# Memory keys, memory values and halo in ten pieces inside the past tiles; loads reordered, products on zeros first

## The chip, the cores and the metric

The program runs on 8 cores of one Trainium2 chip, four on each of two dies, with no traffic between the cores. Its time is the device time of the slowest core in microseconds. Each core has a TensorE (PE), a VectorE (DVE), a ScalarE (ACT), a GpSimd (POOL), a SyncE (SP) that here issues all DMAs, and 16 DMA engines.

## What is computed

One layer over 4096 frames of width 1024. After an RMSNorm one projection feeds three head groups: gated linear attention with a state carried over chunks of 64 frames, attention in a window of 128 frames with partial rotary, and cross-attention into 256 memory tokens. Each is gated, one output projection joins them, a last norm closes.

```python
h = rms_norm(x, g_norm[l]); proj = h @ w_in[l]
(gq, gk, gv, gz, g_lr, sq, sk, sv, sz, xq, xz) = jnp.split(proj, split_idx, axis=-1)
log_a = jax.nn.log_sigmoid(g_lr @ w_a2[l] + b_a[l]) / GLA_TAU
o_g = rms_norm(gla_chunk_causal(gq * GLA_DK ** -0.5, gk, gv, log_a), g_gla[l]) * jax.nn.silu(gz)
o_s = swa_with_sinks(partial_rope(sq, positions), partial_rope(sk, positions), sv, sinks[l]) * jax.nn.silu(sz)
# keys and values of the memory: rms_norm(mem, g_mem) @ w_mem_kv
o_x = memory_cross_attention(xq, mem, g_mem[l], w_mem_kv[l]) * jax.nn.silu(xz)
x = x + jnp.concatenate([o_g, o_s, o_x], axis=-1) @ w_out[l]
```

## The kernel before

Each core owns 512 frames, four tiles of 128 rows. The state ahead of its first frame it builds itself from earlier frames: the loop of **past tiles**, i = 0 to 14 (`NEAR` = 15; more follow only if a flag says that the decay has not faded). The kernel has four stages: start (past tile 0, the memory, the halo), loop of past tiles 1 to 14, tile 0's projections with the last weight splits, and the four own tiles with the output.

The order of work on an engine is the order in which the code of its block is written; semaphores alone tie the engines together. Nothing schedules it anew.

A past tile on PE is: `past_sum` of the tile before, in four parts (24 float16 products into the state), `past_lrT` (a transpose of the low-rank columns), `past_z`, half of the next tile's `past_project` (4 float32 products of 272 columns; the trace counts each float32 product as two instructions), `past_cum`, and `past_project_rest`. Around it: DVE takes the low-rank columns out (`past_low_rank`, tile p_lr), ACT computes three functions (`past_log`), DVE `past_la`, PE `past_cum`, ACT `past_decay`, DVE three steps of `past_kdec`, whose last lets the next `past_sum` start.

Beside this, ACT and DVE turn seven groups of weights (KVL, SQ, GQK, XQZ, GV, GZ, SZ) into float16 pairs. A group has a raw load of 2 MB (KVL 1.1 MB) into one of four rooms, three sums of magnitudes on ACT (`magnitudes`), a scale (`group_bound`, `group_top`, `group_scale`), a high half (`split_high`, 5 blocks on ACT and 3 on DVE) and a low half (`split_low`, 8 blocks on DVE). A group takes three past tiles (`divmod(i, 3)`). ACT's place in tile i is `split_beside(i, slot)`: slot 0 between key and log, slot 1 between the next tile's square and `past_decay(i)`.

Ahead of the loop, PE does the memory keys (16 float32 products of 256 columns), the halo (8 of 272: key and value of the 128 frames ahead of the core's own), the transposes of the memory's row scales, and the memory values (16 of 256). `HALO_*` and `MEM_*` are counts of semaphores for the steps of both.

SP issues the loads in the written order too. `past_load(i)` brings tile i by rows and waits for the low half of tile i-2 (`xlo`); `past_load_turned(i)` brings it transposed and waits for the projection of tile i-2. Tile 0 of the own frames waits in x_in.

Of the kernel before, what the change touches and what calls it, by code (L numbers as in the profile page):

```python
# [22 lines left out]
P = 128  # L23
# [58 lines left out]
PARTS = 3  # L82

# [41 lines left out]
def build_kernel(nc, x, mem, pos, g_rows_in, w_groups, w_a2_b, g_gla, sinks, w_mem, w_out, g_final, x_past, x_past_t,  # L125
                 mem_t, w_past, core_masks, out):
    ctx = ExitStack()
    with ctx:
# [49 lines left out]
        small = sb("small", [P, 288])  # L178
# [3 lines left out]
        def column(n):  # L182
            used[0] += n
            assert used[0] <= 288
            return small[:, used[0] - n:used[0]]
# [26 lines left out]
        far_flag = column(1).bitcast(I32)  # L212
        p_lr = sb("p_lr", [P, GLA_LR])
# [54 lines left out]
        mem_in = W[:, GOFF[GZ]:GOFF[GZ] + 2 * D].rearrange("p (b d) -> p b d", b=MB)  # L268
# [41 lines left out]
        def xT_landed(i):  # L310
            return 16 * (i // 2 + 1 if i < NEAR else i - NEAR + 1)
# [30 lines left out]

        def past_ps(i):
            return (proj[0], turn[1])[i % 2][:, 0:PAST_COLS]
# [9 lines left out]
        halo_ps = kv_ps[:, 0:GCOLS[KVL]]  # L354
# [15 lines left out]
        def read_out(name, n, lag=0):  # L370
# [8 lines left out]
            mem_in_s memT_in gn_in past_top_s wa2_pos_in  # L379
# [28 lines left out]
        HALO_XT, HALO_PS, HALO_KV, HALO_ROPE_T, HALO_ROPE, HALO_K2, HALO_V, HALO_KT_PS, HALO_KT = (int(n) for n in np.cumsum([1, 1, 1, 4, 2, 1, 1, 1, 1]))  # L408

        MEM_TOP, MEM_MEAN, MEM_RS, MEM_KEYS = (int(n) for n in np.cumsum([KD, MB, MB, 2]))  # L410
        MEM_SQUARE, MEM_RS_ALL, MEM_VALUES = (int(n) for n in np.cumsum([MB, 1, MB]))
        MEM_KEYS_PS, MEM_RS_PS, MEM_VALUES_PS = (int(n) for n in np.cumsum([2, 1, MB]))
# [3 lines left out]

        proj_ps = [sem(f"proj_ps{g}") for g in range(NG)]
# [32 lines left out]
        def _(sp):  # L450
# [26 lines left out]
            past_load_turned(0)  # L477
# [3 lines left out]
            past_load(0)  # L481
            sp.dma_start(wa2[0:GLA_LR + 1, :], w_a2_b).then_inc(s["wa2_pos_in"], 16)
            sp.dma_start(pos_in, pos).then_inc(s["wa2_pos_in"], 16)
# [3 lines left out]
            past_load(1)  # L487
            sp.dma_start(mem_in, mem.rearrange("(b p) d -> p b d", p=P)).then_inc(s["mem_in_s"], 16)
            raw_load(KVL)
            sp.dma_start(mem_w[:, :, XA_W:2 * XA_W], w_mem[:, :, XA_W:2 * XA_W]).then_inc(memw_in[1], 16)  # L490
            for dst, source in ((gg, g_gla), (sink_b[:], sinks.partition_broadcast(P)), (masks, core_masks)):
                sp.dma_start(dst, source).then_inc(memw_in[1], 16)  # L492

            sp.wait_ge(s["halo"], HALO_XT)
            past_load_turned(2)
            raw_load(SQ)
            past_load(2)

            sp.wait_ge(s["halo"], HALO_PS)
            sp.dma_start(x_in[:, 0, :], x[0:P, :]).then_inc(x_in_s[0], 16)  # L500
            raw_load(GQK)

            for i in range(3, NEAR):
                past_load_turned(i)
                past_load(i)
                if i == 7:
                    split_through(sp, KVL)
                    raw_load(XQZ)
                if i == 10:
                    split_through(sp, SQ)  # L510
                    raw_load(GV)
                if i == 12:
# [49 lines left out]
        def _(pool):  # L562
            g = nc.gpsimd
            g.memset(ident[:], 0.0).then_inc(s["misc_set"], 1)
# [3 lines left out]
            g.memset(minus_half, -0.5).then_inc(s["misc_set"], 1)  # L568
            g.memset(w_parts[:, :, PARTS:PARTS + 1], 1e-20).then_inc(s["misc_set"], 1)
# [4 lines left out]
            g.memset(state[:], 0.0).then_inc(s["misc_set"], 1)  # L574
# [1803 lines left out]
```

## Time and profile before

| | us |
|---|---|
| median of 3 runs | 418.46 (416.77 to 418.61) |
| the profiled execution, its time | 418.75 |
| its span, slowest core (core 0) | 417.0 |
| spans of the eight cores | 412.9 to 417.0 |
| busy on core 0: PE, DVE, ACT, POOL | 385.5, 268.5, 217.4, 50.2 |

The time of an execution is 1.75 us more than the span of its slowest core, which is counted from the first to the last instruction. Times below are those of core 0, from the start of its span. The past tiles begin at 46.77 us and end at 161.24 us.

### The profile page before, as it was taken

Reading aid. Unit: us, or ns where it says so; the run is one execution under the profiler, and the core shown is the slowest. Engines: PE = TensorE matmul, PEld = TensorE weight load, DVE = VectorE, ACT = ScalarE, POOL = GpSimd, SP = SyncE. Lnnn points to the kernel's source line nnn. Section 1 sums busy time; section 2 is a strip of 40 time slices with the busy share of each in tenths; the row PEclk is TensorE's granted clock in tenths of the full one; section 3 lists DMA queues with packets and bytes.
Section 4 is the critical chain, followed back from the end, with each engine's and each line's share of the span. In section 5 each row is a group of like instructions: output and inputs, shape, how many; then the busy total and the mean of one; then the engine's idle time right before and its main releaser. Section 6 shows DMA issues by size and latency. Waiting matters only on the chain.

```text
span 417.0 us, 7036 instructions; the slowest of 8 cores (412.9 to 417.0 us)
## 1 busy us (share of the span) xinstructions
PE 385.5 (92%) x2509; PEld 241.2 (58%) x2509; DVE 268.5 (64%) x677; ACT 217.4 (52%) x388; POOL 50.2 (12%) x118
## 2 busy tenths in 40 slices
PE   0988989999999899999999999999999999998993
PEld 0666767777677666565555556455654555455531
DVE  0781366887878688587727825674558478984542
ACT  1156287887779878674166743632243473632110
POOL 4111012112101210011020101110110100012000
PEclk9998999999999999999999999999999999999998
DMA  7999953395667522203023230000058021001102
GB/s 172 309 296 295 323 183 101 108 321 178 204 252 260 194 85 122 97 11 126 27 101 103 101 102 2 2 0 2 2 201 303 1 103 50 2 2 50 52 3 97
DMA packets 12202, 51.53 MB, mean 124 GB/s; under 512 B 1777, under 2 KB 3842, under 8 KB 10114
## 3 DMA queue, kind: packets, MB, share of 16 engines
q1 hardware_dynamic: 12162, 51.03, 36.4%
q8 instruction: 22, 0.36, 0.4%
q14 instruction: 18, 0.15, 0.1%
HBM read 48.92 MB, written 2.10 MB: 122 GB/s over the span
## 4 chain that ended last, share of the span: by engine, by line
PE 73%; DVE 8%; issue 6%; SPq 6%; DMA 2%; ACT 2%; DVEq 0%; POOLq 0%; POOL 0%; ACTq 0%
PE proj L1880 49%; PE score L1880 10%; PE turn L1880 4%; PE decay_ps L1880 3%; DMA small<-core_masks 2%; SPq L492 2%; PE kv_ps L1880 2%; SPq L461 2%; DVE W L1216 1%; PE turn L2257 1%; PE score L2102 1%; PE turn L1889 1%; ACT decay L854 1%; DVE decay L1341 1%; PE turn L2279 1%
## 5 line engine op out<-in xcount | busy, mean ns | idle before, releaser
L1880 PE MATMUL proj<-W,hT_hi 128*128 128x512 f16 (+1 forms) x448 | 125.7, 365 | 0.0
L1880 PE MATMUL proj<-W,hT_lo 128*128 128x512 f16 (+1 forms) x224 | 81.7, 365 | 0.0
L1880 PEld LDWEIGHTS proj<-W,hT_hi 128*128 128x128 f16 x448 | 42.3, 98 | 44.6 <-issue 3.1
L1880 PE MATMUL proj<-w_pk,hT_hi 128*128 128x272 f32 x128 | 33.7, 410 | 10.3 <-DVE w_pk L1387 10.3
L1880 PEld LDWEIGHTS proj<-W,hT_lo 128*128 128x128 f16 x224 | 21.9, 98 | 23.2
L1880 PEld LDWEIGHTS proj<-w_pk,hT_hi 128*128 128x128 f32 x128 | 24.8, 200 | 15.2 <-issue 10.3
L1880 PE MATMUL turn<-w_pk,hT_lo 128*128 128x272 f32 x112 | 28.1, 394 | 0.0
L623 POOL TENSOR_TENSOR small<-small 128x1 f32<-128x1 f32 x15 | 12.7, 850 | 123.0 <-DVE small L1285 123.0
L1880 PE MATMUL proj<-W 128*128 128x512 f16 x120 | 26.6, 379 | 0.0
L1216 DVE SCALAR_TENSOR_TENSOR W<-scratch,small,W 128x512 f16<-128x512 f32 (+1 forms) x40 | 25.8, 685 | 0.0
L1880 PE MATMUL score<-gqk,W 128*128 128x256 f16 x168 | 22.5, 273 | 1.2 <-issue 0.9
L881 ACT ACTIVATE tanh_z<-proj,small 128x512 f32<-128x512 f32 (+1 forms) x12 | 7.4, 616 | 31.0 <-PE proj L1880 30.8
L1361 DVE SCALAR_TENSOR_TENSOR gates<-tanh_z,proj 128x512 f32<-128x512 f32 (+1 forms) x12 | 7.2, 599 | 24.9 <-ACT tanh_z L881 24.9
L1880 PEld LDWEIGHTS turn<-w_pk,hT_lo 128*128 128x128 f32 x112 | 20.5, 190 | 4.0 <-issue 0.3
L812 ACT ACTIVATE tanh_z<-gates 128x1024 f16<-128x1024 f32 x15 | 15.6, 1043 | 11.6 <-DMA gates<-x_past 11.6
L790 ACT ACTIVATE W<-scratch,small 128x1365 f32<-128x1365 f32 (+3 forms) x15 | 19.8, 1318 | 0.5
L1880 PEld LDWEIGHTS proj<-W 128*128 128x128 f16 x120 | 11.5, 98 | 13.8 <-issue 0.6
L1880 PEld LDWEIGHTS score<-gqk,W 128*128 128x128 f16 x168 | 15.2, 98 | 7.1 <-DVE gqk L1345 4.2
L803 ACT ACTIVATE W<-scratch,small 128x512 f16<-128x512 f32 (+1 forms) x25 | 15.5, 670 | 6.4 <-DVE small L1194 6.4
L997 ACT ACTIVATE x_hi<-W 128x512 f16<-128x512 f32 x8 | 5.0, 626 | 25.6 <-DVE W L1627 19.9
L1880 PE MATMUL score<-W 128*128 128x256 f32 x64 | 16.1, 413 | 2.3 <-DMA small<-core_masks 2.0
L1880 PE MATMUL proj<-W,w_pk 128*128 128x512 f32 x40 | 17.9, 597 | 0.0
(327 smaller groups left out, 742.5 us busy)
## 6 DMA issues: line engine op xcount, KB each, us to landing
scratch<-w_group SPq DMA_DIRECT2D x4, 2048.0 KB, 11.1
gates<-x_past SPq DMA_DIRECT2D x15, 512.0 KB, 5.4
w_pk<-w_out SPq DMA_DIRECT2D x5, 1024.0 KB, 4.9
hT_hi<-x_past_t SPq DMA_DIRECT2D x8, 512.0 KB, 4.3
W<-w_group SPq DMA_DIRECT2D x2, 2048.0 KB, 14.7
W<-w_out SPq DMA_DIRECT2D x2, 2048.0 KB, 8.5
hT_lo<-x_past_t SPq DMA_DIRECT2D x7, 512.0 KB, 7.2
W<-w_mem SPq DMA_DIRECT2D x2, 1024.0 KB, 16.9
```

Source lines behind the costliest of these rows:

```text
L461: sp.dma_start(x_p[b], x_past[i]).then_inc(x_past_in[b], 16)
L492: sp.dma_start(dst, source).then_inc(memw_in[1], 16)
L623: g.tensor_tensor(p_rs[:, i % 2:i % 2 + 1], p_ms[:, i % 2:i % 2 + 1], minus_half[:, 0:1], ALU.pow)\
L790: a.activation(junk, raw_rooms[RAW[g][0]][:, begin:end], ACT.Abs, scale=g_top, accum_out=w_parts[:, g, part:part + 1]).then_inc(s["w_sum_s ...
L803: a.activation(w_hi(g)[:, k, :], raw(g)[:, k, :], ACT.Copy, scale=block_scale(g, k))\
L812: a.activation(square_junk, x_p[i % 2], ACT.Square, accum_out=p_ss[:, i % 2:i % 2 + 1])\
L854: a.activation(decay[:], cum_ps, ACT.Exp).then_inc(q["dec"], 1)
L881: a.activation(tanh_z[:, 0:width], ps[:, cols], ACT.Tanh, scale=unscale_half[:, g:g + 1])\
L997: a.activation(y_junk[:, cols], y[t][:, cols], ACT.Square, scale=D ** -0.5, accum_out=y_ss[:, 2 * t + h:2 * t + h + 1]).then_inc(s["y_ss"], 1)
L1216: v.scalar_tensor_tensor(out=w_lo(g)[:, k, :], in0=raw(g)[:, k, :], scalar=block_scale(g, k), in1=w_hi(g)[:, k, :], op0=ALU.mult, op1=ALU. ...
L1361: v.scalar_tensor_tensor(out=gates[:, n.p, at:at + width], in0=tanh_z[:, 0:width], scalar=1.0, in1=ps[:, cols], op0=ALU.add, op1=ALU.mult) ...
L1880: return t_.matmul(o, lhsT=l, rhs=r, start=first, stop=last)
```

## The change

- PE first runs `WARM_UP` = 9 products of 256 columns on the zeroed state, once POOL has set it (POOL sets it first now, and eight constants for the rotary angles).
- The first loads are split: half of w_pk, half of tile 0 transposed, tile 0, the other halves. Then come tiles 1, the raw KVL, tile 2, a second copy of tile 0 (into x_in, for the halo), tile 3, and between the tiles the memory. The raw SQ follows tile 3 and the memory's rows; the second half of the memory's weights and the small loads come in i = 5. XQZ, GV and GZ are issued one tile later; GZ now waits for the last memory piece.
- The scaling of w_pk goes from DVE to ACT. The rotary angles go to DVE's start, and the eight products for them become one.
- The memory keys become four pieces of 8 products of 128 columns, in i = 4 to 7, the values four in i = 8 to 11, the halo two in i = 1 and 2 (its low-rank columns are no longer computed). A piece lies on PE between the first half of `past_project(i + 1)` and `past_cum(i)`, in the unused columns' bank of tile i. What prepares and reads them goes into the same tiles on ACT and DVE.
- `past_low_rank(i + 1)` now stands ahead of `past_nearer(i)` and `group_scale`.
- The weight groups shift by one tile (`divmod(i - 1, 3)`): the first one's sums lie partly ahead of the loop, and the last blocks of XQZ and GV are left for the time behind it.

The core of the diff:

```diff
+            past_load_turned(1)
+            past_load(1)
+            raw_load(KVL)
+            past_load_turned(2)
+            sp.dma_start(x_in[:, 0, :], x_past_t[0]).then_inc(x_in_s[0], 16)
+            past_load(2)
+            past_load_turned(3)
             sp.dma_start(memT, mem_t).then_inc(s["memT_in"], 16)
+            past_load(3)
+            sp.dma_start(mem_in, mem.rearrange("(b p) d -> p b d", p=P)).then_inc(s["mem_in_s"], 16)
+            raw_load(SQ)
+            past_load_turned(4)
             sp.dma_start(mem_w[:, :, 0:XA_W], w_mem[:, :, 0:XA_W]).then_inc(memw_in[0], 16)
...
+            for k in range(KD):
+                act.wait_ge(wpk_in[k * 2 // KD], 16)
+                a.activation(w_pk[:, k, :], w_pk[:, k, :], ACT.Copy, scale=gn[:, k:k + 1]).then_inc(s["wpk_s"], 1)
...
-                g, phase = divmod(i, 3)
+                g, phase = divmod(i - 1, 3)
                 if phase == 0:
                     if slot == 0:
                         magnitudes(g, 2)
-                    else:
+                    elif g:
                         split_high(g - 1, 4, HIGH_A)
...
-            split_high(GV, 2, HIGH_A)
-            for part in range(1, PARTS):
+            split_high(GV, 0, HIGH_A)
+            for part in range(PARTS):
                 magnitudes(GZ, part)
...
-            split_low(GV, (6, 7, 0, 1, 2, 3, 4))
+            split_low(XQZ, (4,))
+            split_high(GV)
+            split_low(GV, (5, 6, 7, 0, 1, 2, 3, 4))
...
+                for k in range(KD):
+                    if i < VALUES_AT:
+                        ins = mm(beside_ps(i), mem_w[:, k, part * P:(part + 1) * P], memT[:, k, b * P:(b + 1) * P], k == 0, k == KD - 1)
...
                 if i + 1 < NEAR:
                     past_project(i + 1)
+                beside(i)
                 past_cum(i)
```

PE, from the row behind the first past tiles' products to the second tile of the loop, before: the memory (score<-W, and decay_ps<-ident) and the halo (kv_ps<-scratch) stand ahead of the first `past_sum` (score<-gqk,x_in).

```order
L1880 MATMUL score<-W 128x256 x8
L1880 MATMUL proj<-la,after 128x256
L1880 MATMUL score<-W 128x256 x8
L1880 MATMUL kv_ps<-scratch,x_in 128x272 x8
L1939 MATMUL decay_ps<-ident,memT_k_hi 128x128 x2
L1880 MATMUL score<-W 128x256 x16
L1880 MATMUL score<-gqk,x_in 128x256 x6
```

The same place now, and one tile with a piece of the memory (turn<-W); line numbers are those of the changed file.

```order
L1914 MATMUL proj<-la,after 128x256
L1914 MATMUL turn<-w_pk,hT_lo 128x272 x4
L1914 MATMUL score<-gqk,x_in 128x256 x6
...
L1914 MATMUL proj<-w_pk,hT_hi 128x272 x4
L1914 MATMUL turn<-W 128x128 x8
L1914 MATMUL proj<-la,after 128x256
L1914 MATMUL proj<-w_pk,hT_hi 128x272 x4
```

The first `past_sum` follows the projection of tile 1 at once, and each piece stands between the two halves of a projection.

ACT in past tile 2, now: W,small<-scratch,small is the first sum of magnitudes of SQ, which waits for SQ's raw load; decay<-proj is `past_decay(2)`, and x_hi,small<-W the squares of the memory's rows.

```order
L862 ACTIVATE gqk<-proj,small 128x256
L833 ACTIVATE W<-scratch,small 128x272 x2
L870 ACTIVATE la_e<-proj 128x256
L872 ACTIVATE la_e<-la_e 128x256
L874 ACTIVATE la_e<-la_e 128x256
L842 ACTIVATE tanh_z,small<-gates 128x1024
L820 ACTIVATE W,small<-scratch,small 128x1365
L881 ACTIVATE decay<-proj 128x256
L851 ACTIVATE W<-gates,small 128x1024
L796 ACTIVATE qkv<-proj,small 128x128
L787 ACTIVATE x_hi,small<-W 128x1024 x2
```

Before, that sum stood in tile 1, at the same place ahead of that tile's decay.

DVE behind the loop, before (the three rows on small 1x1 set the flag, L1216 is `split_low` of GV) and now:

```order
L1504 CAST small<-small 1x1
L1216 SCALAR_TENSOR_TENSOR W<-scratch,small,W 128x512 x7
L1508 COPY kT_first<-turn 128x2x64
```

```order
L1534 CAST small<-small 1x1
L1241 SCALAR_TENSOR_TENSOR W<-scratch,small,W 128x512
L1231 TENSOR_SCALAR W<-scratch,small 128x512 x3
L1241 SCALAR_TENSOR_TENSOR W<-scratch,small,W 128x512 x8
L1540 COPY kT_first<-turn 128x2x64
```

The first of the new rows is the last low block of XQZ, for which the raw load of SZ waits.

## Rows read from the trace of the kernel before

**Rows 1.** Stretches: length, busy us of each engine (instructions), PEclk, DMA share, GB/s.

```profile
46.77:161.24 114.47, 108.10 (x638) 80.40 (x639) 89.79 (x240) 88.93 (x160) 16.61 (x33) 1.00 0.58 197
0.00:46.77 46.77, 31.36 (x120) 24.27 (x121) 20.13 (x73) 17.58 (x31) 8.91 (x30) 0.96 0.91 275
161.24:417.00 255.76, 246.06 (x1753) 136.57 (x1752) 158.62 (x364) 110.85 (x198) 24.70 (x55) 0.99 0.17 63
```

**Rows 2.** Timeline of PE before the loop: start, us, instruction, count [idle before, releaser].

```profile
10.29 5.77 PE L1880 MATMUL proj<-w_pk,hT_hi 128*128 128x272 f32 x16 [10.29 <-DVE w_pk L1387]
...
37.37 8.83 PE L1880 MATMUL score<-W 128*128 128x256 f32 x32 [2.05 <-DMA small<-core_masks]
46.77 0.83 PE L1880 MATMUL score<-gqk,x_in 128*128 128x256 f16 x6 [0.57 <-ACT mem_v L773]
```

**Rows 3.** The same values on core 1, and core 0's stretch with the lower clock.

```profile
35.37 7.17 PE L1880 MATMUL score<-W 128*128 128x256 f32 x32 [1.32 <-DVE memT_k L1277]
```

```profile
38.00:40.00 2.00, 2.00 (x7) 1.53 (x6) 0.00 (x0) 1.21 (x3) 0.00 (x0) 0.50 0.89 272
```

**Rows 4.** Start: timeline of DVE, ACT and POOL.

```profile
12.39 2.42 DVE L1391 TENSOR_REDUCE small<-w_pk 128x1 f32<-128x2176 f32 x1
```

```profile
12.56 1.06 ACT L812 ACTIVATE tanh_z<-gates 128x1024 f16<-128x1024 f32 x1 [10.48 <-DMA gates<-x_past]
...
33.59 1.28 ACT L858 ACT_TABLE_LOAD   x1
```

```profile
18.78 1.10 POOL L633 TENSOR_TENSOR small<-small 128x1 f32<-128x1 f32 x1 [3.27 <-DVE small L1401]
```

**Rows 5.** SP's issue of the raw SQ, and its time from issue to landing.

```profile
28.63 0.64 SPq L452 DMA_DIRECT2D scratch<-w_group  x1
```

```profile
scratch<-w_group SPq DMA_DIRECT2D x1, 2048.0 KB, 16.3
```

**Rows 6.** Groups of PE and of weight loads by form: busy, mean ns of one.

```profile
L1880 PE MATMUL score<-W 128*128 128x256 f32 x64 | 16.1, 413 | 2.3 <-DMA small<-core_masks 2.0 <-DMA W<-w_mem 0.3
...
L1880 PEld LDWEIGHTS score<-W 128*128 128x128 f32 x64 | 13.1, 208 | 5.0 <-DVE memT_k L1277 2.3 <-DVE W L1258 0.7
```

**Rows 7.** Timeline of PE: 64 float32 instructions of 128 columns, and eight float32 transposes.

```profile
183.77 6.06 PE L1880 MATMUL score<-scratch,w_pk 128*64 128x128 f32 x64
...
280.08 1.04 PE L2257 MATMUL turn<-ident,scratch 128*128 128x128 f32 x8
```

**Rows 8.** Loop: first sums on PE in tiles 2, 3 and 14, and PE's largest wait.

```profile
56.81 0.83 PE L1880 MATMUL score<-gqk,W 128*128 128x256 f16 x6 [0.28 <-DVE gqk L1345]
...
64.51 0.83 PE L1880 MATMUL score<-gqk,W 128*128 128x256 f16 x6
...
155.80 0.83 PE L1880 MATMUL score<-gqk,W 128*128 128x256 f16 x6
```

```profile
PE turn L1975 <- DVE p_lr L1302: 4.2, 6, 1.1
```

**Rows 9.** Tile 1 of the loop: ACT's sum of magnitudes, DVE's last step of kdec.

```profile
53.73 1.42 ACT L790 ACTIVATE W<-scratch,small 128x1365 f32<-128x1365 f32 x1
```

```profile
56.33 0.42 DVE L1345 TENSOR_TENSOR gqk<-decay,gqk 128x256 f16<-128x256 f32 x1
```

**Rows 10.** Behind the loop: the raw SZ (issue, landing), DVE's bound of SZ, PE's top of SZ, second tile's x_lo and transposes.

```profile
152.31 0.33 SPq L452 DMA_DIRECT2D scratch<-w_group  x1
```

```profile
scratch<-w_group SPq DMA_DIRECT2D x1, 2048.0 KB, 7.9
```

```profile
174.70 0.16 DVE L1183 TENSOR_REDUCE small<-small 128x1 f32<-128x4 f32 x1 [4.28 <-issue]
...
191.99 1.28 DVE L1161 SCALAR_TENSOR_TENSOR x_lo<-x_in,small,x_hi 128x1024 f16<-128x1024 f32 x1
```

```profile
178.38 0.27 PE L1913 MATMUL turn<-ident,small 128*128 128x128 f32 x1
...
194.95 0.61 PE L1889 MATMUL turn<-ident,x_hi 128*128 128x128 f16 x8
```

More of the change, by code:

```diff
@@ L654, in _ @@
             for i in range(NEAR):
+                if i == KEYS_AT - 1:
+                    for b in range(MB):
+                        memory_pow(b)
                 if i + 1 < NEAR:
@@ L657, in _ @@
                     past_key_scale(i + 1)
-                if i == 0:
-                    for b in range(MB):
-                        memory_pow(b)
-                if i == 2:
+                if i == HALO_AT + 2:
                     halo_rope()
@@ L898, in _ @@
             exp_ln_table()
-            memory_row_scales()
-            for part in range(PARTS):
-                magnitudes(KVL, part)
-            act.wait_ge(s["halo"], HALO_PS)
-            act.wait_ge(past["rs"], 1)
-            a.activation(qkv[:, 1, SWA_W:SWA_W + GCOLS[KVL]], halo_ps, ACT.Copy, scale=p_rs[:, 0:1])\
-                .then_inc(s["halo"], 1)
-            memory_values()
+            past_square(0)
+            past_high(0)
+            past_log(0)
+            past_square(1)
+            past_key(0)
+            past_decay(0)
+            past_high(1)
+            for part in range(PARTS - 1):
+                magnitudes(KVL, part)
             def split_beside(i, slot):
-                g, phase = divmod(i, 3)
+                g, phase = divmod(i - 1, 3)
                 if phase == 0:
@@ L1392, in _ @@
             past_mean(0)
+            dve.wait_ge(s["misc_set"], SET)
+            dve.wait_ge(past["rs"], 1)
+            v.tensor_copy(halo_rs, p_rs[:, 0:1]).then_inc(s["halo"], 1)
             past_low_rank(0)
@@ L1418, in _ @@
-            for j in range(ROPE_HALF):
-                step(v.tensor_scalar(ang[:, :, j:j + 1], posf.unsqueeze(2), float(inv[j]), None, ALU.mult))
-            for scale, bits, count in ((4096.0, 7, 6), (1.0, 11, 4)):
-                step(v.tensor_scalar(turns_i, ang, float(1.0 / (2.0 * np.pi * scale)), None, ALU.mult))
-                step(v.tensor_copy(turns_f, turns_i))
-                for part in two_pi_parts(scale, bits, count):
-                    step(v.scalar_tensor_tensor(out=ang, in0=turns_f, scalar=-part, in1=ang, op0=ALU.mult,
-                                                op1=ALU.add))
@@ L1488, in _ @@
                 past_kdec(i)
+                if i == VALUES_AT + 4:
+                    memory_tops()
+                if phase == 0:
+                    group_top(g)
+                if not last_near:
+                    past_low_rank(i + 1)
                 past_nearer(i)
@@ new lines, in halo_piece, with beside @@
+            def halo_piece(i):
+                part = i - HALO_AT
+                if i == HALO_AT:
+                    pe.wait_ge(s["halo"], HALO_XT)
+                    wait_raw(pe, KVL)
+                for k in range(KD):
+                    ins = mm(beside_ps(i), halo_xT[:, k * P:(k + 1) * P], halo_w[:, k, part * SWA_KVW:(part + 1) * SWA_KVW],
+                             k == 0, k == KD - 1)
+                ins.then_inc(s["halo"], 1)
+            def beside(i):
+                halo, memory = HALO_AT <= i < HALO_AT + 2, KEYS_AT <= i < VALUES_AT + 4
+                if halo or memory:
+                    pe.wait_ge(past["k"], i + 1)
+                    pe.wait_ge(past["lr"], i + 1)
+                    (halo_piece if halo else memory_piece)(i)
```

334 lines of the change are left out of this document (175 added, 159 removed).

## The prediction, made before the changed kernel was run

> **What bounds the kernel now.** I read the stretches first, then the timelines of each engine in the start and behind the loop, then the groups by form. In the loop and behind it PE works 108.1 of 114.5 us and 246.1 of 255.8 us; ahead of the loop it works only 31.4 of 46.8 us, while the DMA engines are 91% busy [rows 1]. So the start is where something can be won. There PE stands still until 10.29 us, works on past tile 0, then through memory keys and halo, waits 2.05 us for the last small load, does the values from 37.37 on, and reaches the first `past_sum` at 46.77 us [rows 2]. The loop needs none of this: it needs only the past tiles. But a busy queue of loads says that the start cannot simply be cut: what the loop reads has to land.
>
> **Taken away ahead of the loop.** Everything between the projection of tile 1 and 46.77. The new first `past_sum` I place at 24.5 us, step by step. The scaled w_pk, tile 0 and its turned form are 2.2 MB, as before, and the last of them landed at 12.56, when ACT's square began [rows 4]; in the new order the second half of w_pk lands a little ahead of that, at about 11.7, and ACT scales its four blocks in some 0.45 us each, to 13.5. Then DVE takes the maximum over w_pk (2.42 us [rows 4], to 15.9); ACT reloads its table (1.28 us [rows 4]) and squares tile 0, to 16.4. Low-rank columns and the decay's chain follow at the old distances, the scale of the keys with GpSimd's 1.10 us [rows 4], the last step of kdec ends at about 24.4. The old kernel began that maximum at 12.39, so moving the scaling to ACT costs a good microsecond; the angles, which lay in DVE's way for some 6 us ahead of the first kdec, give back more. Bounds: 23 to 27 us. The start is thus 22.3 us shorter.
>
> **The products on zeros.** The first 16 instructions of PE, of 272 columns, took 5.77 us [rows 2]; by core 1's 7.17 us for 32 of 256 columns [rows 3] they should take 3.8: PE began slowly. Nine products are 18 instructions of 256 columns; even at twice 0.22 us each they end at about 9 us, just as the first blocks of w_pk are scaled, so they cost nothing. What they can give is at most 2.0 us, and it goes to a projection for which DVE and ACT are not ready before 17.5 us. I count zero.
>
> **Put into the loop.** Ten pieces of 8 float32 products of 128 columns. Such a product is not in the trace. Nearest from below: 32 products of 128 columns with a 64-wide stationary side take 5.99 us from start to the next start, 0.19 us each [rows 7]; the old keys and values, with 256 columns, took 7.17 us per 32 instructions where the clock stayed up [rows 3], that is 0.22 us an instruction, and half the columns make 0.11. Eight float32 transposes of a 128-wide stationary side took 0.11 us each too [rows 7]. So a piece is 16 x 0.11 = 1.75 us and the ten are 17.5 us, with 0.2 for the transposes of the row scales. From above: a float32 weight load of 128 columns is recorded at 0.208 us [rows 6]. It hides behind 256 columns. If it cannot hide behind 128, an instruction takes up to 0.21 us and a piece 3.4 us. I take 1.75, since the transposes load the same width in 0.11 us.
> The Trainium skill (TensorE: Matmul & The Clock Gate, sections "LDWEIGHTS (loading the stationary operand)" and "Back-to-back issue gap") gives a load as columns / 1.2 ns, 107 ns for 128 columns, and says that the spacing of products is set by load and product both; it speaks against narrow pieces. By that rule, if the two did not overlap, an instruction would be an estimated 0.21 us as well.
>
> **The first tiles wait for loads.** This is the step that I trust to decide the size. SP issued the raw SQ as its twelfth large load at 28.63 and it landed 16.3 us later, at 44.9 [rows 5]. By the shapes, 11.1 MB had then been asked for up to and with SQ. In the new order the loads up to and with SQ are other ones (four past tiles more or less whole, only half the memory's), and they are again 11.1 MB. The queue is busy from the start in both, and SQ is again behind it: it is issued only after tile 1's low half, at about 27.5. So I let it land at 44.9 again; earlier by 3 us if the small descriptors of the old order had held it up, later by 1 us for a gap while SP waits for tile 0's low half.
> Who waits: in the new order ACT sums SQ's magnitudes in tile 2, ahead of `past_decay(2)`. Tile 1 of the loop takes 24.5 to 34.1 (7.7 us as between two first sums [rows 8], 1.75 for the halo piece, 0.15 slack), and PE has done its own work of tile 2 by 43.5. From the start of such a sum of magnitudes to the next tile's first product 3.1 us passed before (53.73 to 56.81 [rows 8, 9]). So tile 3 begins at 44.9 + 3.1 = 48.0, after PE has stood for 4.5 us. In the old kernel PE fell to the lower clock after its 2.05 us of waiting: 0.50 was granted from 38 to 40 us (1.2 of 2.4 GHz), and the values took 8.83 us against 7.17 on core 1 [rows 2, 3]. I add these 1.7 us once.
>
> **The rest of the loop.** Tile 3, without a piece: 7.7 + 1.7 = 9.4, to 57.4. Tiles 4 to 11: 7.7 + 1.75 + 0.05 = 9.5 each, 76.0, and 0.2, to 133.6. Tiles 12 and 13: 7.8 each, to 149.2. Tile 14 to the own tile: 5.4 as before (155.80 to 161.24 [rows 8, 1]), to 154.6. The waits of PE for the low-rank columns, 4.2 us in six tiles [rows 8], are gone in this sum, because `past_low_rank` no longer stands behind the scale of a group. The memory's work on ACT and DVE, some 5 us on each over ten tiles, has room: both were busy for 89 and 90 of 114 us [rows 1], and the new tiles are 1.75 us longer. Its cover is PE's own length; in a tile without a piece it would cost its full price. The loop ends at 154.6 instead of 161.24: 6.6 us earlier.
>
> **Behind the loop something is lost.** ACT has 3 more high blocks-worth of GV and one sum more, about 2.9 us, DVE the last block of XQZ and four of GV, 2.7 us. The raw load of SZ, issued at 152.31, 9 us ahead of the loop's end, landing 7.9 us later [rows 10], now waits for XQZ's last low half, about 3.6 us behind the loop's end: it lands at +11.5. Three sums of 1.6 us make +16.4, and DVE's bound of SZ, before at 174.70 = +13.5 [rows 10], comes at +16.6, 3.1 us later. PE's turn of it stood at 178.38 = +17.1 [rows 10] and just escapes. But the chain from this bound runs on over DVE and ACT to the second tile's x_lo, which ended at 193.27, 1.7 us before PE's transposes at 194.95 [rows 10]. Moved by 3.1 it makes PE wait about 1.5 us. Bounds 0 to 4.
>
> **Sum.** -6.6 + 1.5 = -5.1 us. The profiled execution took 418.75 us, 0.3 more than the median of 418.46, so I forecast **413.7 us**.
>
> **Rivals.**
> (a) The loads come sooner than I think, or the sum in tile 2 finds them there: no wait of 4.5 us, no fall of the clock, no loss behind the loop. Then 48.0 becomes 43.6, and 413.7 - 4.4 - 1.7 - 1.5 = 406.1 us. For it: the new loads of the tiles have fewer short rows. Against: the queue is 91% busy.
> (b) **Slower: the weight load decides a narrow product.** Place: each of the ten pieces on PE. Price: up to 1.65 us a piece, and the first two lie ahead of the wait for SQ, so eight count: 13 us at the full 0.208 us, 427 us; halfway, at 0.16 us, 420.1. It turns to slower than before from about 0.15 us an instruction. For it the recorded 0.208 us; against it the transposes.
> (c) The queue of loads keeps biting: 8 MB follow SQ up to tile 6, at about 0.3 MB per us another 26 us, to about 70, and tile 6 is wanted at about 67. With the small loads between, tiles 5 to 7 lose 3 to 6 us more: 417 to 420 us.
> (d) It does not take effect: the pieces fill no gap, since each stands ahead of a `past_cum` that waits for DVE anyway, and the loop gets longer by all that the start lost: 418.5 us.
>
> **Chances.** Forecast 0.53 (410 to 416.4), (a) 0.15, (b) 0.14, (c) 0.13, (d) 0.05. A measurement of this kernel tells about 0.5% from no change, 416.4 to 420.5. Faster are (a) and all but 0.02 of the forecast: 0.66. Within 0.5% are that 0.02, (d), 0.10 of (c) and 0.02 of (b), its mild end: 0.19. Slower is the rest of (b) and (c): 0.15. The range that leaves out 2 in 10, the full price of (b) and the best of (a), is 408 to 421.
>
> **What would show it.** The first `past_sum` at 24.5 us; the decay of tile 2 behind a load that lands at 45 and a gap of 4 to 5 us on PE ahead of tile 3, with a granted clock of 0.5 behind it; 16 instructions of a piece in 1.75 us; tiles of 9.5 us; the loop's end at 154.6; SZ issued behind the loop and PE's transposes of the second tile waiting. Wrong it is if a piece takes over 2.5 us, if PE waits for loads after tile 3, or if a new wait shows in each tile.

## The result, and the profile after

| | before | after |
|---|---|---|
| median, us | 418.07 (416.77 to 418.61, 4 executions) | 455.13 (454.55 to 455.54, 4 executions) |
| ratio, with its 95% interval | | 1.0895 (1.0847 to 1.0942) |
| span of the slowest core, profiled | 417.0 | 453.3 (core 3) |
| spans of cores 0, 1, 4, 5 | 417.0, 412.9, 415.7, 416.6 | 423.7, 420.4, 419.3, 424.2 |
| spans of cores 2, 3, 6, 7 | 414.9, 416.0, 415.7, 414.5 | 450.6, 453.3, 451.9, 449.8 |

The forecast was 413.7 us, with a range of 408 to 421 and 0.66 for faster. The kernel became 9% slower. The first thing to read is the list of cores of the profile after: span, and mean granted clock.

```profile
core 0: 423.7 us, clock 0.979
core 1: 420.4 us, clock 0.979
core 2: 450.6 us, clock 0.911
core 3: 453.3 us, clock 0.901
core 4: 419.3 us, clock 0.979
core 5: 424.2 us, clock 0.971
core 6: 451.9 us, clock 0.905
core 7: 449.8 us, clock 0.912
```

Before, no core lay under 0.991. Now two pairs of neighbours are at 0.91. The stretches of core 3 say where (columns as in [rows 1]):

```profile
0.00:162.55 162.55, 147.51 (x856) 115.38 (x857) 103.93 (x295) 105.97 (x197) 22.92 (x72) 0.94 0.66 208
162.55:187.00 24.45, 18.97 (x100) 10.65 (x100) 16.40 (x40) 17.99 (x29) 0.00 (x0) 0.85 0.35 133
187.00:343.00 156.00, 156.00 (x976) 84.63 (x975) 76.19 (x193) 55.71 (x95) 15.94 (x39) 0.81 0.12 42
343.00:453.30 110.30, 101.46 (x681) 52.33 (x679) 68.77 (x138) 40.03 (x81) 8.74 (x16) 0.99 0.20 76
```

For 156 us PE is busy all the time at a granted clock of 0.81, which is neither 1.00 nor the 0.50 of [rows 3]; the whole **plateau**, as I call such a stretch, lasts from 185.5 to 348.4 us. At full clock the same work is an estimated 156 x 0.81 = 126 us, so the plateau costs 30 us, and 453.3 less 30 is about core 0's 423.7. Which cores have it changes between executions: 11 of 20 pairs in the five executions of this kernel. One such pair is enough to make the time. (The table's median leaves out the fifth of these executions, 472.8 us, 4% above the others.)

The stretches of core 0, which has no plateau, answer to [rows 1]:

```profile
0.00:26.23 26.23, 17.63 (x57) 12.80 (x57) 11.83 (x41) 13.14 (x25) 7.21 (x37) 0.93 0.71 208
26.23:51.14 24.91, 19.05 (x124) 15.49 (x124) 12.65 (x39) 13.52 (x29) 1.68 (x4) 0.99 0.90 280
51.14:161.33 110.19, 106.24 (x677) 84.59 (x678) 79.53 (x216) 79.46 (x145) 14.69 (x31) 0.99 0.56 195
161.33:180.54 19.21, 14.11 (x80) 8.54 (x80) 11.68 (x27) 14.09 (x23) 0.00 (x0) 0.82 0.32 117
```

The first `past_sum` starts 20.5 us sooner than before, and the loop ends at 161.33 where it ended at 161.24. Nothing is left of the head start. Then 19.2 us pass in which PE works for 14.1. Its timeline there, core 0:

```profile
169.29 0.38 PE L1914 MATMUL proj<-W,hT_lo 128*128 128x512 f16 x1
172.62 1.14 PE L1914 MATMUL score<-gqk,W 128*128 128x256 f16 x9 [2.96 <-issue]
175.91 0.80 PE L1914 MATMUL score<-gqk,W 128*128 128x256 f16 x3 [2.15 <-issue]
176.51 1.48 PE L1914 MATMUL decay_ps<-gqk,W 128*128 128x256 f16 x6
177.79 1.48 PE L1914 MATMUL kv_ps<-gqk,W 128*128 128x256 f16 x6
179.07 0.42 PE L1950 MATMUL turn<-ident,small 128*128 128x128 f32 x1
```

Two gaps that wait for nothing the profile shows stand around the last `past_sum`, where before there was one of 0.91 us at most (core 0):

```profile
170.48 1.47 PE L1880 MATMUL score<-gqk,W 128*128 128x256 f16 x12 [0.91 <-issue]
```

Behind the new gaps six products take 1.48 us instead of 0.83: half clock. All eight cores have both gaps, 2.96 to 4.32 and 1.61 to 2.44 us. The raw load of SZ is under way during the first (SP issues it, ACT waits for it):

```profile
164.94 0.33 SPq L470 DMA_DIRECT2D scratch<-w_group  x1
```

```profile
173.81 1.43 ACT L820 ACTIVATE W<-scratch,small 128x1365 f32<-128x1365 f32 x1 [3.93 <-DMA scratch<-w_group]
```

So there are two questions: where the head start went, and what the gaps and the plateau have to do with each other. The second is by far the larger.

### The profile page after: what moved, and what is told of

Same layout as the page of the kernel before. It is cut to its first block, busy times and chain, and to the rows that moved or that the text cites. A ratio compares the mean times of both kernels' runs of the same rounds, so it can differ in the third digit from the quotient of the medians.

```text
span 453.3 us, 7261 instructions; the slowest of 8 cores (419.3 to 453.3 us)
## 1 busy us (share of the span) xinstructions
PE 423.9 (94%) x2607; PEld 263.0 (58%) x2607; DVE 265.3 (59%) x664; ACT 219.7 (48%) x399; POOL 47.6 (11%) x127
## 4 chain that ended last, share of the span: by engine, by line
PE 79%; DMA 6%; issue 6%; DVE 5%; ACT 2%; SPq 1%; POOL 0%; DVEq 0%; POOLq 0%; ACTq 0%
PE proj L1914 54%; PE score L1914 7%; PE turn L1914 6%; DMA scratch<-w_group 4%; PE decay_ps L1914 4%; PE kv_ps L1914 3%; DMA w_pk<-w_past 2%; PE turn L2310 1%; PE score L2155 1%; PE turn L1923 1%; PE turn L2332 1%; DVE W L1326 0%; PE turn L2221 0%; DVE W L1241 0%; DVE W L1676 0%
## 5 line engine op out<-in xcount | busy, mean ns | idle before, releaser
L1914 PE MATMUL proj<-W,hT_hi 128*128 128x512 f16 (+1 forms) x448 | 143.1, 408 | 0.0
L1914 PE MATMUL proj<-W,hT_lo 128*128 128x512 f16 (+1 forms) x224 | 91.2, 407 | 0.0
L1914 PEld LDWEIGHTS proj<-W,hT_hi 128*128 128x128 f16 x448 | 46.0, 106 | 55.3 <-issue 43.8
L1914 PEld LDWEIGHTS proj<-W,hT_lo 128*128 128x128 f16 x224 | 23.8, 106 | 29.1 <-issue 23.0
L1914 PE MATMUL proj<-w_pk,hT_hi 128*128 128x272 f32 x128 | 35.5, 424 | 3.9 <-DMA hT_hi<-x_past_t 3.9
L1914 PE MATMUL proj<-W 128*128 128x512 f16 (+1 forms) x184 | 34.4, 343 | 0.0
L1914 PEld LDWEIGHTS proj<-W 128*128 128x128 f16 (+1 forms) x184 | 19.3, 131 | 14.1 <-issue 0.6
L1374 DVE TENSOR_TENSOR decay<-gqk,decay 128x256 f32<-128x256 f32 x15 | 6.4, 426 | 35.8 <-ACT decay L881 35.8
L1914 PEld LDWEIGHTS score<-gqk,W 128*128 128x128 f16 x168 | 15.9, 100 | 16.0 <-DVE gqk L1378 7.7
L881 ACT ACTIVATE decay<-proj 128x256 f32<-128x256 f32 x15 | 5.7, 383 | 25.3 <-PE proj L1914 25.3
L1326 DVE SCALAR_TENSOR_TENSOR W<-gates,small,W 128x1024 f16<-128x1024 f32 x14 | 17.7, 1263 | 0.0
```

The source lines that it names most:

```text
L881: a.activation(decay[:], cum_ps, ACT.Exp).then_inc(q["dec"], 1)
L1326: v.scalar_tensor_tensor(out=buf[:, 1, :], in0=x_p[i % 2], scalar=p_rs[:, i % 2:i % 2 + 1], in1=buf[:, 0, :], op0=ALU.mult, op1=ALU.subtra ...
L1374: v.tensor_tensor(decay[:], k_p[:, i % 2, :], decay[:], ALU.mult).then_inc(q["kdec"], 1)
L1914: return t_.matmul(o, lhsT=l, rhs=r, start=first, stop=last)
```

## Experiments on the plateau

A run counts as fallen if one core's mean clock is under 0.945. The old kernel ran beside all of them: 10 of its 71 executions fell. Medians below are of all executions of a kernel, ratios only of those in which neither kernel fell (and p3's without one of 423.51 us of the old kernel). Gaps are those of the profiled execution.

**The start without products on zeros**, `WARM_UP = 0` in the changed kernel.

> The changed kernel without the nine products on zeros, all else the same. Theory A (the gap): behind the loop PE stands for about 3 and then 2 us around the last past_sum, falls to the lower clock, and comes back from it straight into the own tile's projections; this is what leaves pairs of cores at a granted clock of 0.81 for some 160 us. Theory B (the start): the products on zeros, or what they do to the clock early on, are the cause. A expects no change: about 455 us, pairs of cores at 0.90 to 0.91 mean clock. B expects all cores near 0.98 and about 426 us. If both are wrong and the loop with its pieces is the cause (C), 455 us too.

450.32 us (444.19 to 450.61), 4 of 4 fallen. The products on zeros are not what makes cores fall behind the loop. But the second gap is gone on every core, with only the first left:

```profile
165.80 2.03 PE L1914 MATMUL score<-gqk,W 128*128 128x256 f16 x12 [2.89 <-issue]
```

**SZ early**, in the changed kernel:

```diff
+                if i == NEAR - 2:
+                    split_low(XQZ, (4,))
...
-            split_low(XQZ, (4,))
             split_high(GV)
```

> The changed kernel with the last low block of XQZ done in past tile 13, so that the raw load of SZ is issued some 15 us ahead of the loop's end and has landed ahead of the branch, as before. Theory A: the gaps of 2.96 and 2.15 us on PE shrink to the old 0.9 us (code behind the branch no longer comes in beside 2 MB of SZ), no core falls to half clock at 170 to 180 us, no core stands at 0.81 behind it; own tiles start at 161, so about 417 to 419 us. Theories B and C (the start, the denser loop): the gap goes, worth 5 to 7 us, but pairs of cores keep 0.81 and the time stays at 447 to 452 us.

464.95 us (449.12 to 467.48), 6 of 6 fallen, against the expectation of theory A. Its profile explains that: the first gap has gone, the second has stayed (core 0 shown), 1.5 to 2.3 us on all cores.

```profile
169.21 1.14 PE L1915 MATMUL score<-gqk,W 128*128 128x256 f16 x9 [0.34 <-issue]
172.35 0.49 PE L1915 MATMUL score<-gqk,W 128*128 128x256 f16 x3 [2.00 <-issue]
```

So there are two gaps with two causes. In four of the six executions a pair had a mean clock of 0.86, which fits two plateaus in one execution; these were not profiled.

**SZ late, in the old kernel**: `sp.wait_ge(proj_ps[KVL], 1)` ahead of `raw_load(SZ)`.

> The old kernel with one edit: SP issues the raw SZ only when PE has done the own tile's first projection (about 3 us behind the loop's end), as it happens in the changed kernel. Theory A: PE shows gaps of 3 to 5 us around the last past_sum, a granted clock of 0.5 behind them, and in most executions pairs of cores at 0.81 for 160 us: about 450 us. Under B or C only the gaps and the later SZ: 422 to 425 us, no plateau at 0.81.

451.0 us (449.4 to 451.77), 4 of 4 fallen, 14 of 16 pairs. One moved load turns the old kernel into one as slow as the changed one, with the first gap alone (core 0, then its plateau as above):

```profile
169.04 1.48 PE L1881 MATMUL score<-gqk,W 128*128 128x256 f16 x12 [3.30 <-issue]
```

**Products on zeros in the old kernel.**

```diff
+            pe.wait_ge(s["misc_set"], 1)
+            for _ in range(9):
+                mm(score[0][:, 0:2 * GLA_DV], state[:, 0, 0, :], state[:, 1].rearrange("p j v -> p (j v)"), True, True)
```

> The old kernel with the nine products on zeros ahead of everything, once the state is set. Theory A and C: no more than 1 us either way, 417 to 420 us, no core at 0.81. Theory B: pairs of cores at 0.81 for a long stretch, 440 us or more.

434.29 us (433.69 to 435.4), 5 of 5 fallen, but at another place. Core 2:

```profile
0.00:10.26 10.26, 6.30 (x18) 4.85 (x19) 0.82 (x4) 1.28 (x1) 4.41 (x24) 1.00 0.74 174
10.26:14.50 4.24, 3.91 (x16) 2.93 (x16) 3.90 (x8) 1.15 (x2) 0.00 (x0) 1.00 1.03 348
16.00:178.00 162.00, 157.35 (x758) 117.46 (x759) 107.03 (x305) 106.47 (x192) 18.59 (x38) 0.82 0.62 196
180.00:431.00 251.00, 242.12 (x1723) 133.48 (x1721) 154.91 (x355) 106.91 (x192) 24.62 (x55) 1.00 0.18 64
```

The products on zeros do what I left uncounted, the 16 instructions of past tile 0 take 3.91 us instead of the 5.77 of [rows 2]; and then the plateau comes, from 15 to 175 us on this core. It costs some 16 us here and not 30: the stretch up to the own tiles becomes longer by about 16 us on 145, less than the clock's fifth. Theory B is thus true of the old kernel, in its own start, and not what happens behind the loop of the new. What trips the clock there is open: PE also stood for 2.58 us between the products on zeros and past tile 0, and for 1.79 us as the plateau began, and the changed kernel, with the same nine products and waits of 2.66, 1.11 and 2.99 us behind them on core 0, has no plateau in its start on any core of its profile.

**Both gaps taken away**: SZ early and no products on zeros, in the changed kernel.

> The changed kernel with both: the raw SZ loaded ahead of the loop's end, and no products on zeros. The runs so far show two gaps on PE around the last past_sum: 3 to 4 us where the branch for the far tiles ends (gone once SZ had landed before, there from 2.8 to 4.3 us in the old kernel too once SZ came late), and about 2 us after nine of its products (there only with the nine products on zeros, whatever SZ does). Theory A2: any gap of 2 us or more there, with or without a load beside it, is enough for pairs of cores to fall to 0.81 behind it. Then this kernel has neither gap, its clock stays up behind the loop, and it takes 413 to 418 us. Theory C (the denser loop itself does it): pairs at 0.81 again, 440 us or more.

421.84 us, 4 of 10 fallen with one pair each, 6 not: these took 420.45 to 422.1 us, and their ratio to the old kernel is 1.0066 (1.0039 to 1.0093). I had expected 413 to 418. Theory C, the denser loop, is thus not needed for most of the effect, but it is not out: why 4 of 10 still fell is open (gaps of up to 1.85 us are left on two cores). The two versions below that build on this one fell in 3 of 10 and 3 of 5, while the old kernel beside the three fell in 1 of 21 and 2 of 19. Behind the loop nothing is lost any more; core 0 from the own tile's first product to the end, against 255.76 in [rows 1]:

```profile
157.85:414.10 256.25, 246.24 (x1753) 136.53 (x1752) 160.44 (x368) 113.41 (x202) 24.64 (x55) 1.00 0.18 66
```

**Four products on zeros** instead of nine, SZ early.

> The changed kernel with SZ early and four products on zeros instead of nine. If the second gap comes from where the code of the last past_sum lies (the gap follows the number of instructions ahead of it), it moves or vanishes: then as the kernel with none, 413 to 418 us, unless the start itself trips. If the products on zeros as such are to blame, pairs of cores fall to 0.81, in the start or behind the loop: 430 us or more.

422.98 us, 1 of 6 fallen, where 413 to 418 was expected. The second gap has moved by some products, and gaps of 2.0 us are left on cores 0 and 1. On core 3 it went from the score bank to the last six:

```profile
169.32 1.47 PE L1915 MATMUL score<-gqk,W 128*128 128x256 f16 x12 [0.61 <-issue]
172.93 0.81 PE L1915 MATMUL kv_ps<-gqk,W 128*128 128x256 f16 x6 [1.48 <-issue]
```

Its place follows the number of PE instructions ahead of it. That speaks for code that arrives in pieces: the profile has DMA queues of their own for instructions (`q8 instruction: 23, 0.38, 0.4%` on core 0, 23 packets of 16 KB). In the changed kernel, core 0, one of these packets starts at 170.1 us, inside the first gap, and the next at 173.5, just ahead of the second. The Trainium skill (Runtime: NRT & Kernel Launch, section "Instruction fetch mechanics") says that code is fetched ahead in sequence only, in blocks, and that a taken branch to code outside the window has to wait for its block. The traces fit this, with up to 0.91 us at this branch in the old kernel, and 2.8 to 4.3 us with 2 MB of SZ on the same DMA engines; that the engine waits for code is argued from this and not shown directly.

**The gap alone**, in the old kernel, with no load moved: PE waits ahead of the last `past_sum` for ACT's sums of SZ.

```diff
+            pe.wait_ge(s["w_sum_s"], PARTS * NG)
             for part in range(3):
                 past_sum(NEAR - 1, part)
```

> The old kernel with one wait more: PE starts the last past_sum only when ACT has summed all of SZ, some 2.3 to 3 us later than before; no load is moved and no code of the start is changed. Theory A2: the gap alone makes pairs of cores fall to 0.81: 440 to 450 us in most executions. If it takes the load of SZ beside the gap, or a gap made by missing code, then 420 to 423 us and the clock stays up.

447.43 us (446.57 to 449.35), 6 of 6 fallen, 18 of 24 pairs. Core 0, the gap and the stretches around it:

```profile
169.88 1.49 PE L1880 MATMUL score<-gqk,W 128*128 128x256 f16 x12 [2.38 <-ACT W L790]
```

```profile
169.50:177.00 7.50, 7.12 (x46) 4.48 (x47) 4.30 (x15) 3.64 (x9) 0.00 (x0) 1.00 0.36 110
180.00:338.00 158.00, 158.00 (x983) 85.40 (x981) 77.72 (x197) 57.41 (x97) 15.96 (x39) 0.81 0.15 51
```

This settles that a gap at this place is enough: 2.38 us of standing still cost 29 us. The half clock is not needed, since cores 6 and 7, a pair, both ran at 1.00 from ahead of the gap up to the fall.

**Does any gap do it?** The same kind of wait was put into the old kernel seven more times, at other places or with other lengths.

> The old kernel with one gap of about 2 us on PE inside past tile 8: PE waits for that tile's kdec ahead of the second half of the next projection, which are float32 products. The same length of gap behind the loop, ahead of float16 products, took the old kernel to 446 us and more. Theory A2a: any gap of 2 us on a busy PE is enough, wherever it is: 440 us or more in most executions. Theory A2b: it needs what follows behind the loop, the dense float16 projections: then 419 to 421 us, clock up.

> The old kernel with a gap of about 2.9 us on PE inside past tile 8 (PE waits for the first bound of the memory values there), again ahead of float32 products. The gap of 1.7 us at the same place changed nothing but its own length; the gap of 2.4 us behind the loop took the kernel to 447 us in each execution. If the length alone decides, pairs of cores fall to 0.81 behind it: 440 us or more in most executions. If it needs the dense float16 products of the own tiles behind it: 421 to 423 us, clock up.

> The old kernel with a gap of about 3.2 us on PE inside the own tile 0, ahead of the projection with GZ at 196 us (PE waits until DVE has written the state), thus 26 us behind the branch and followed by float16 products of 512 columns. If a gap ahead of dense float16 products is enough, wherever it is: pairs of cores at 0.81 from about 205 us on, 445 us or more. If it takes the place behind the loop (the branch, the last past_sum): 420 to 422 us, clock up.

> The old kernel with a gap of about 2.1 us on PE ahead of the own tile 0's projection with GZ (PE waits for the last low half of SZ). The gap of 2.5 to 2.8 us at this place left no core at 0.81, but nearly every core fell to half clock there for some 2 us; behind the loop, with a gap of 2.4 us, most cores kept the full clock through it and then fell to 0.81. If it is the return from the gap at full clock into dense float16 products that does it, this shorter gap is worse than the longer: pairs at 0.81, 445 us or more. If the place behind the loop is needed: 420 to 423 us, clock up.

> The old kernel with a gap of 3.5 to 5 us behind the loop, ahead of the last past_sum (PE waits there until DVE has written the bound of SZ), with no load beside it. If the return at full clock does it, every core now falls to half clock first and none to 0.81: 423 to 427 us. If the gap at this place is enough, whatever the clock: pairs at 0.81, 448 to 453 us.

> The old kernel with a gap of about 3 us on PE directly behind the last past_sum, ahead of the own tile 0's projection with GQK (PE waits until the state's products are scaled). Behind the gap come float16 products of 512 columns while DVE and ACT are both busy splitting GZ, as after the gaps that led to 0.81; behind the gap ahead of GZ (no fall) ACT had little to do. If that meeting decides, or the place within some microseconds of the loop's end: pairs at 0.81, 447 us or more. If only a gap ahead of the last past_sum itself does it: 420 to 423 us.

> The old kernel with a gap of about 2.5 us on PE 3 us behind the loop's end, ahead of the own tile 0's projection with SQ (PE waits for ACT's sums of GZ). Behind it follow 5 us of SQ, the branch, the last past_sum and GQK. If a return from a gap into dense float16 products with DVE and ACT at work behind the loop decides: pairs at 0.81, 445 us or more. If the gap has to stand at the last past_sum or behind it: 421 to 423 us.

| where PE waits | gap, us | median, us | fallen | pairs |
|---|---|---|---|---|
| past tile 8, r1 | 1.72 | 420.61 | 0 of 10 | 0 of 40 |
| past tile 8, r2 | 2.63 | 422.62 | 0 of 5 | 0 of 20 |
| ahead of SQ, r7 | 2.65 | 447.34 | 3 of 4 | 6 of 16 |
| ahead of the last `past_sum`, m4 | 2.38 | 447.43 | 6 of 6 | 18 of 24 |
| the same, r5 | 4.23 to 4.66 | 451.75 | 3 of 3 | 12 of 12 |
| ahead of GQK, r6 | 2.23 to 3.67 | 448.4 | 4 of 4 | 9 of 16 |
| ahead of GZ, r4 | 1.74 to 2.33 | 423.47 | 0 of 3 | 0 of 12 |
| ahead of GZ, r3 | 2.27 to 2.81 | 424.0 | 0 of 4 | 0 of 16 |

In the first 15 us behind the loop these waits of over 2 us led to a fall in 16 of 17 executions, the longest in every pair; in the loop and ahead of GZ, at some 196 us, waits of 1.7 to 2.8 us led to none in 22. (The gaps of 0.6 to 2.0 us that m2 has at the last `past_sum` led to one in 6.) r4 and r5 ran on one chip, r2 and r3 on another, so the chip is not the difference. In r5 every core first dropped to half clock and fell all the same, so my guess that only a return at full clock counts is wrong (r4 had put it to the test from the other side: its cores 0 and 4 kept 1.00 and did not fall). Core 2 of r6, the stretch behind its gap, and the same on core 0, which did not fall:

```profile
172.90:178.00 5.10, 5.10 (x24) 2.29 (x25) 4.96 (x14) 4.21 (x7) 0.00 (x0) 1.00 0.38 153
```

```profile
172.90:178.00 5.10, 5.10 (x26) 2.39 (x24) 5.10 (x9) 4.74 (x8) 0.00 (x0) 1.00 0.14 56
```

Behind r6's gap, PE's return meets float16 products of 512 columns, a DVE busy for nearly all of the time and a busy ACT (4.96 and 4.21 of 5.10 us). In m4, which fell more often, products of 256 columns come first and the two are busy for only 4.30 and 3.64 of 7.50 us. Ahead of GZ ACT had almost nothing to do (0 to 0.7 of 2 us in r4), and in the loop the products that follow are float32. That gives no rule: no run changed the work of ACT and DVE alone, and core 0 of r6 had the same meeting without a fall. It stays open what makes these 15 us special. In r7 the profiled execution was the one that did not fall, so where its plateaus lie is open too.

The Trainium skill (TensorE: Matmul & The Clock Gate, section "Seeing it yourself") knows a limit at 13/16 of the clock, which is 0.81, for the whole die once three of its cores run dense products, held while the load lasts. The number agrees. The rest does not here: pairs of cores fell and not dies, 61 of 71 executions of the old kernel ran the same products on all eight cores without it, and it ended after about 160 us with the load going on.

## Experiments on the lost head start

**SQ's sum later**, on top of the version without gaps: ACT's first sum of SQ stands behind the decay of tile 2.

> As the kernel with SZ early and no products on zeros, and ACT sums SQ's first third behind the decay and the squares of tile 2 instead of ahead of them, so that PE's tile 3 no longer waits for the raw load of SQ. Expected from the gap of 4.7 us ahead of tile 3 and its half clock: the gap shrinks by 3 to 5 us and the loop ends 3 to 6 us sooner than in the kernel without this edit; 409 to 415 us if the clock stays up. A rival: the next tiles' loads then bite, and nothing is won.

421.32 us (3 of 10 fallen), ratio 1.0043 (1.0015 to 1.0072) where no pair fell; 409 to 415 was expected. The wait did not go but moved by one tile, to the decay's own input:

```profile
55.46 0.70 PE L1917 MATMUL proj<-la,after 128*128 128x256 f32 x2 [3.93 <-DVE la L1358]
```

**SQ ahead of the memory's loads**, and the memory one tile later, on the same base:

```diff
-        HALO_AT, KEYS_AT, VALUES_AT = 1, 4, 8
+        HALO_AT, KEYS_AT, VALUES_AT = 1, 5, 9
...
+            raw_load(SQ)
+            past_load(3)
             sp.dma_start(memT, mem_t).then_inc(s["memT_in"], 16)
-            past_load(3)
+            past_load_turned(4)
             sp.dma_start(mem_in, mem.rearrange("(b p) d -> p b d", p=P)).then_inc(s["mem_in_s"], 16)
-            raw_load(SQ)
-            past_load_turned(4)
```

> The changed kernel with SZ early and no products on zeros, and in the loop: the raw SQ is issued ahead of the memory's rows and their turned form (2 MB), the memory's eight pieces stand one tile later, and DVE takes the memory's bounds behind la of tile 12/13 instead of ahead of it. By the prediction's own step SQ lands about 6 us sooner, so that tile 3 does not wait (0 to 1 us instead of 3 to 4.7) and no core falls to half clock there; the bounds' 1.4 us go too. The loop ends at 153 to 156 us on every core and the time is 411 to 415 us, 6 to 9 less than the 420.5 to 422 of the kernel without these. Rival: the loads of tiles 3 and 4 take SQ's place as the ones waited for, and 418 to 421 us stay.

429.04 and 430.44 us where no pair fell, 446.94 as the median of all five. Tile 3 no longer waits; tile 4 does, because its rows come behind the memory's, and tile 14 gets its turned rows late, for a reason that was not looked into (ACT, then PE, core 0):

```profile
57.17 1.06 ACT L842 ACTIVATE tanh_z<-gates 128x1024 f16<-128x1024 f32 x1 [6.43 <-DMA gates<-x_past]
```

```profile
61.31 1.04 PE L1914 MATMUL score<-gqk,W 128*128 128x256 f16 x4 [6.37 <-DVE gqk L1378]
...
154.47 2.18 PE L1914 MATMUL proj<-w_pk,hT_hi 128*128 128x272 f32 x4 [3.93 <-DMA hT_hi<-x_past_t]
```

Of my rivals this was (c). In the orders tried, a wait taken from one tile came back at the next. The first 60 us of core 0, the version without gaps and then the old kernel:

```profile
0.00:60.00 60.00, 42.47 (x223) 31.86 (x224) 33.50 (x106) 36.77 (x72) 12.70 (x51) 0.97 0.86 274
```

```profile
0.00:60.00 60.00, 42.77 (x191) 32.67 (x192) 28.83 (x99) 25.86 (x48) 9.84 (x32) 0.97 0.86 265
```

PE works for 42.5 and 42.8 us, and the DMA engines are at 0.86 in both. The old order, with the memory's products ahead of the loop, did as much by 60 us.

**One part alone: the low-rank columns first**, in the old kernel.

> The old kernel with one part of the change alone: DVE takes the low-rank columns of the next tile out ahead of the nearer sums and of a group's scale (and reads a group's top ahead of them). By the prediction this removes PE's waits of 4.2 us in six tiles; the loop then ends some 4 us sooner and the time is 413.5 to 415 us. Rival: the wait only moves, to the kdec or the next decay, and 417 to 418.5 us stay. If a gap of 2 us opens behind the loop because PE is earlier there, pairs of cores fall to 0.81 and it takes 440 us or more.

416.68 us (the profiled one 414.62), ratio 0.9952 (0.9922 to 0.9982) where no pair fell. The loop takes 111.52 us (45.59 to 157.11) instead of 114.47, so of the 4.2 us of waits 2.95 were won; six tiles became 0.3 to 1.2 us shorter each, and a wait of 0.55 us for lrT is new. 2 of 10 fell, against 2 of 19 of the old kernel beside it.

**A version that beats both**: this, and the three small loads ahead of the raw KVL.

```diff
+            for dst, source in ((gg, g_gla), (sink_b[:], sinks.partition_broadcast(P)), (masks, core_masks)):
+                sp.dma_start(dst, source).then_inc(memw_in[1], 16)
             raw_load(KVL)
```

> A version meant to beat both: the old kernel with the next tile's low-rank columns taken out first (this alone gave 0.9952 of the old time), and the three small loads issued ahead of the raw KVL, so that PE's wait of 1.7 to 2 us for the last of them ahead of the memory values goes on the cores that have it. Expected: as p1 (its fast executions 414.6 to 417.1 us), 0 to 1 us less, so 414.5 to 416.5 us; the rival is that their short rows delay the raw KVL ahead of which they now stand, and nothing is won.

414.05 us (413.68 to 416.56, 6 executions, none fallen), ratio 0.991 (0.9879 to 0.9941) to the old kernel, whose median on that chip was 419.03. No core waits for core_masks any more; the eight cores now lie within 410.2 to 412.4 us. Its interval overlaps that of the version before, so what the loads give by themselves is not shown; and as the old kernel did not fall on that chip either (0 of 11), this says nothing on the plateau.

```profile
0.00:44.68 44.68, 30.31 (x120) 23.52 (x121) 20.12 (x73) 17.36 (x31) 8.88 (x30) 1.00 0.93 278
44.68:156.19 111.51, 107.92 (x638) 80.68 (x638) 89.74 (x240) 89.58 (x160) 16.85 (x33) 1.00 0.65 207
```

## Why the prediction was wrong, point by point

- **Products on zeros: "cost nothing".** They ended at 8.0 us (predicted 9) and delayed nothing. But they were counted as free, and with their 18 instructions came a gap of about 2 us in the last `past_sum`, gone without them and moved with four. That side of an edit was not in the sum.
- **First `past_sum` at 24.5**, bounds 23 to 27: 26.23 on core 0, 25.4 to 27.5 on the others. Mis-sized by 1.7, most of it at one load: the second half of w_pk was there at 13.14 instead of 11.7, ACT's scaling ended at 14.8 instead of 13.5, DVE's maximum at 17.35 instead of 15.9, and PE turned the low-rank columns at 18.94. (PE had waited 2.66 and 1.11 us for the halves of the turned tile 0, but was done with them by 16.)
- **A piece in 1.75 us**: right. The 16 instructions of the halo piece take 1.79 us from start to start, 0.11 us each; the recorded 0.208 us of a load hides behind the product. Rival (b) is out.

```profile
31.53 1.95 PE L1914 MATMUL turn<-scratch,x_in 128*128 128x128 f32 x16
33.32 0.60 PE L1914 MATMUL proj<-la,after 128*128 128x256 f32 x2
```

- **SQ lands at 44.9, tile 3 starts at 48.0 after 4.5 us and then runs at half clock**: mechanism right, the landing mis-placed by 3.1 us. ACT's sum began at 48.05, the load took 17.8 us instead of 16.3 and was issued at 30.19; the gap was 4.70 and the products behind it took 1.46 us instead of 0.83.

```profile
48.05 1.43 ACT L820 ACTIVATE W<-scratch,small 128x1365 f32<-128x1365 f32 x1 [6.55 <-DMA scratch<-w_group]
```

```profile
51.14 1.46 PE L1914 MATMUL score<-gqk,W 128*128 128x256 f16 x6 [4.70 <-DVE gqk L1378]
```

- **Tiles of 9.5 us, the loop's end at 154.6**: tiles with a piece take 9.41 to 9.78, but the loop ended at 161.33. The 6.7 us are 3.1 from SQ; 1.9 in tile 5, where turned past tile 6 came 1.29 us late; 1.7 in tile 12, where DVE took the memory's bounds ahead of `past_la`, a wait the sum did not have; and 0.4 in tile 14; the rest cancels. Other cores ended at 155.2 to 162.6, and the slowest decide.

```profile
75.22 2.10 PE L1914 MATMUL proj<-w_pk,hT_hi 128*128 128x272 f32 x8 [1.29 <-DMA hT_hi<-x_past_t]
...
145.26 0.70 PE L1914 MATMUL proj<-la,after 128*128 128x256 f32 x2 [1.41 <-DVE la L1356]
```

- **SZ behind the loop costs 1.5 us at the second tile's transposes**: SZ came about 1 us later than forecast (issued 3.6 us behind the loop's end, ACT's first sum at +12.5, bound at +17.3). The wait at the transposes did not show. The price stood elsewhere: I moved a DMA past a branch and asked who needs its data, not who needs the DMA engines in those 9 us. PE's code did, as far as the traces tell.
- **The step that failed** is the one line that took the stage behind the loop as unchanged but for that 1.5 us. It holds 60% of the time, and the sum had no term for its clock. On core 0 it grew by 6.6 us with the gaps and half clock; on core 3 by 35. No rival contained it: (b) and (c) had the price of a piece and the loads of the loop for slower, at most 427 us.

Of the 37 us, then, about 30 are the plateau, some 6 to 7 the gaps themselves and the half clock behind them, and on core 0 the loop gave back all of its head start. Without the plateau the change would still not have been faster: 1.0066 with both gaps mended.

## What to carry to other kernels

Before a load is moved, look at what else uses the DMA engines while it is under way, code behind a branch among it; and after any edit look at PE's gaps of a few microseconds between stretches of dense products, even where they are paid only once, and at each core's clock, since one gap here cost twelve times its length. The start here was bound by a queue of loads, and work moved out of it won nothing by 60 us: the cheap gain was a wait of the loop itself, taken away in the old kernel by moving a few lines.

## What was not expected of the hardware

- A granted clock of 0.81 for about 160 us (163 on core 3 of the changed kernel), on pairs of neighbouring cores, after a gap of 2 to 5 us on PE at the start of a long dense stretch. It also befalls the old kernel, in 10 of 71 executions.
- Behind a taken branch PE stands for up to 0.91 us here, and for 2.8 to 4.3 us beside a load of 2 MB; code that has to come in fits this. A second gap of 1.5 to 2.4 us moves with the number of instructions ahead of it.
- Eighteen float32 instructions of 256 columns on zeros took 6.30 us at a granted clock of 1.00 at the very start, 0.35 us each, where 0.22 is usual later; behind them past tile 0 took 3.9 instead of 5.8 us.
